# Recurrent unit: its convolution taps, gated input and scan issued as separate steps between the projection's sums, and the first four channels seven products apart

## The chip, the core and the metric

The kernel runs on one NeuronCore of a Trainium2 chip: TensorE (PE, matrix products; its weight loads are listed as PEld), VectorE (DVE), ScalarE (ACT), GpSimd (POOL) and SyncE (SP), which here only issues DMAs. Each engine works through its own list of instructions in order; between engines there are semaphores. The metric is the device time of one execution, in microseconds (us).

## The reference, cut to what matters

Two blocks follow each other on a sequence of 1024 rows of 1024 channels: the first has a spatial gate, a state-space mixer and 16 experts, the second a dilated attention beside a recurrent unit. The change is in the second block, in the recurrent unit:

```python
proj = h @ w_in                      # 1024 x 9216, split into q, k, v, gates, u, ...
u = causal_depthwise_conv(u, conv_w, conv_b)
    # y = b;  for j in range(4): y = y + u[t - j] * w[j]
y_b = (rg_lru(u, ...) * silu(g_lru)) @ w_pb

def rg_lru(u, ...):
    r = sigmoid(blocks(u) @ w_rg + b_rg)
    i = sigmoid(blocks(u) @ w_ig + b_ig)
    log_a = -8 * r * softplus(-lru_lambda)
    a = exp(log_a)
    xin = sqrt(-expm1(2 * log_a)) * (i * u)
    h[t] = a[t] * h[t-1] + xin[t]    # over the 1024 rows
```

## The kernel before, in words

The kernel is one program with a list of instructions for each engine; semaphores are written by hand. In the second block the projection of the gates, of u, and of queries and keys is made in 30 *pairs* of column tiles (`PAIRS`, p = 0 to 29). A pair takes 7 *products* (i = 0 to 6), each of 12 matmuls 128x512 (four slices of the depth, three passes of high and low parts: lines 1383 to 1385), by a scheme of seven products instead of eight quarter products. Its results are put together outside PE: ACT copies product 0 (L2390) and product 4 (L2406) out of PSUM, DVE adds products 1 (L3200), 2 (L3203), 3, 5 and 6 (L3220). Below these DVE instructions are called *sums*. The weights of a pair come by DMA (SP, L1006), POOL makes four sums of their quarters (L1297 to L1300), ACT makes the high part of each of the seven chunks (L2357) and POOL the low part (L1308).

PE may run ahead of the sums only a little: product 5 of a pair writes the bank of product 2 and waits for its sum, product 6 waits for the sum of product 3, and products 2 and 3 of the next pair wait for the sums of products 5 and 6. Product 0 waits for ACT's copy of product 4 of the pair before, product 4 for the copy of product 0.

The first 12 pairs contain the recurrent unit's input u ("lu") and its gate ("lg"). Between their products the recurrent unit runs, in 8 *channels* of 128 columns (c = 0 to 7), each on tiles of 128 columns by 1024 rows:

- *tap 0* on ACT: uc = u * w0 + b (L2446); then taps 1 to 3 on DVE (L3229 twice, L3230);
- *gate*: PE, 8 matmuls (L1853), once uc is there; then ACT: four sigmoids (L2424, L2426), a tanh (L2431), an exponential (L2432). They write the tiles ra, ii and th, of which there is one each, so the sigmoids wait for the scan of the channel before, and the tanh for the store of its result;
- *mix*: DVE ii = ii * uc (L3234), then ACT uc = ra squared (L2436);
- *gated*: DVE th = (uc + 1) * th (L3238). Tap 0 of the next channel writes uc and waits for this;
- *root*: ACT square root of th (L2451);
- *scan*: DVE ii = ii * th (L3244, below *gated input*) and the scan itself (L3245), then SP stores the result.

A function of ScalarE that is not in the table at hand is preceded by an `ACT_TABLE_LOAD`. Where a gate pair ("lg" or "GB") is complete, ACT also turns its sums into silu or sigmoid (L2416, event "act"), and SP stores them.

The order is a list `ORDER2`, which all engines walk through, each taking its own part of an event. An event of the recurrent unit is put behind so many products of the whole run: channel c's step stands behind product number `CHANNEL_AT[c]` plus the step's offset in `CHANNEL_STEPS`. Before the change, one step "conv" held tap 0 and taps 1 to 3, and one step "scan" the gated input and the scan:

```python
CHANNEL_AT = (14, 22, 30, 38, 46, 54, 63, 71)
CHANNEL_STEPS = (("conv", 0), ("gate", 5), ("mix", 7), ("gated", 8), ("root", 9), ("scan", 10))
```

Of the kernel before, what the change touches and what calls it, by code (L numbers as in the profile page):

```python
# [13 lines left out]
SEQ = 1024  # L14
# [126 lines left out]
    return sum(q % 2 == p % 2 for q in GATE_PAIRS if q < p)  # L141


CHANNEL_AT = (14, 22, 30, 38, 46, 54, 63, 71)
CHANNEL_STEPS = (("conv", 0), ("gate", 5), ("mix", 7), ("gated", 8), ("root", 9), ("scan", 10))


def product_events(p, i):
# [232 lines left out]
def build_program(nc, a, out):  # L381
    with ExitStack() as ctx:
# [453 lines left out]
        def tap(i, c):  # L836

            return cols[:, COLS["conv_w"][0] + 8 * i + c:COLS["conv_w"][0] + 8 * i + c + 1]
# [1107 lines left out]
        def _(act):  # L1946
# [433 lines left out]
            for event in ORDER2:  # L2380
# [28 lines left out]
                elif kind == "act":  # L2409
                    p = event[1]  # L2410
                    post_done.wait(act, 5 * p + 5)
                    c11_done.wait(act, p + 1)
                    func = ACT.Silu if PAIRS[p][0] in ("lg", "gatt") else ACT.Sigmoid
                    for f in range(2):
                        x = temps[p % 2][:, 2 * f:2 * f + 2]
                        last = fn(x, x, func)  # L2416
                    last.then_inc(gates_made.sem, 1)
                elif kind == "gate":
                    c = event[1]
                    scanned.wait(act, c)  # L2420
                    for h in range(2):
                        hs = slice(h * HALF, (h + 1) * HALF)
                        bank = b2.wait_full(act, ("lr", c, h))
                        fn(ra[:, hs], bank[:], ACT.Sigmoid, bias=col("b_rg", c)).then_inc(drained2["act"], 1)  # L2424
                        bank = b2.wait_full(act, ("li", c, h))
                        fn(ii[:, hs], bank[:], ACT.Sigmoid, bias=col("b_ig", c)).then_inc(drained2["act"], 1)  # L2426
                    b2.wait_drained(act, ("li", c, 1))
                    act.wait_ge(lru_s_ready, 2)
                    if c:
                        hs_stored.wait(act, 16 * c)  # L2430
                    fn(th, ra, ACT.Tanh, scale=lru_ns[:, c:c + 1])  # L2431
                    fn(ra, ra, ACT.Exp, scale=lru_s[:, c:c + 1]).then_inc(decay_made.sem, 1)  # L2432
                elif kind == "mix":
                    decay_made.wait(act, event[1] + 1)
                    ii_done.wait(act, event[1] + 1)
                    fn(uc, ra, ACT.Square).then_inc(act_to_lru, 1)  # L2436
                elif kind == "conv":
                    c = event[1]
                    p = PAIRS.index(("lu", c // 2))
                    post_done.wait(act, 5 * p + 5)  # L2440
                    c11_done.wait(act, p + 1)
                    if c:
                        act.wait_ge(lru_to_act, c)
                    else:
                        v_stored[1].wait(act, 192)
                    fn(uc, ubufs[c % 2][:, 3:3 + SEQ], ACT.Identity, scale=tap(0, c), bias=col("conv_b", c)).then_inc(  # L2446
                        tap_done.sem, 1)
                elif kind == "root":
                    c = event[1]
                    act.wait_ge(lru_to_act, c + 1)  # L2450
                    fn(th, th, ACT.Sqrt).then_inc(act_to_lru, 1)  # L2451
                elif kind == "E":
                    m_ = NT * event[1] + event[2]
                    nw = 1 + has_previous(event[1] // 2, event[2])
                    act.wait_ge(sm_ready, m_ + 1)
                    for h in range(2):
                        last = fn(SM[m_ % 2][:, h, 0:nw * P], SM[m_ % 2][:, h, 0:nw * P], ACT.Exp,
                                  bias=nmax[:, m_ % 2, h:h + 1], accum_out=Ost[:, m_ % 4, 258 + h:259 + h])
                    last.then_inc(p_ready, 1)
                elif kind == "PT":  # L2460
                    m_ = NT * event[1] + event[2]
                    nw = 1 + has_previous(event[1] // 2, event[2])
                    bank = b2.wait_full(act, event)
                    if m_ >= 2:
                        b2.wait_full(act, ("O", (m_ - 2) // NT, (m_ - 2) % NT))
                    fn(PTs[m_ % 2][:, 0:nw].rearrange("p a b c -> p (a b c)"), bank[:, 0:2 * nw * P],
                       ACT.Copy).then_inc(drained2["act"], 1)
                elif kind == "O":
                    m_ = NT * event[1] + event[2]
                    bank = b2.wait_full(act, event)  # L2470
                    fn(Ost[:, m_ % 4, 0:256], bank[:, 0:256], ACT.Copy).then_inc(drained2["act"], 1)
                elif kind == "y":
                    c = event[1]
                    hs_loaded[c // 4].wait(act, 64)
                    fn(halves(yl_hi[:, c]), yl_raw(c), ACT.Copy).then_inc(yl_high_ready, 1)
# [36 lines left out]
        def _(dve):  # L2512
# [677 lines left out]
            for event in ORDER2:  # L3190
                kind = event[0]
                if kind == "prod":
# [12 lines left out]
                    else:  # L3205
# [12 lines left out]
                        j, bank = {3: (3, 3), 5: (1, 2), 6: (2, 3)}[i]  # L3218
                        dst, x_, y_ = quarter(p, j, v5 if i == 3 else u2, psum[bank])
                        tt2(dst, y_, x_, ALU.add).then_inc(post_done.sem, 1)  # L3220
                elif kind == "conv":
                    c = event[1]
                    p = PAIRS.index(("lu", c // 2))
                    post_done.wait(dve, 5 * p + 5)
                    c11_done.wait(dve, p + 1)
                    tap_done.wait(dve, c + 1)
                    x = ubufs[c % 2]
                    for i in (1, 2):
                        step(stt(uc, x[:, 3 - i:3 - i + SEQ], tap(i, c), uc, ALU.mult, ALU.add))  # L3229
                    stt(uc, x[:, 0:SEQ], tap(3, c), uc, ALU.mult, ALU.add).then_inc(uc_ready, 1)  # L3230
                    dve.wait_ge(uc_ready, c + 1)
                elif kind == "mix":
                    b2.wait_drained(dve, ("li", event[1], 1))
                    tt2(ii, ii, uc, ALU.mult).then_inc(ii_done.sem, 1)  # L3234
                elif kind == "gated":
                    c = event[1]
                    dve.wait_ge(act_to_lru, 1 + 2 * c + 1)
                    stt(th, uc, 1.0, th, ALU.add, ALU.mult).then_inc(lru_to_act, 1)  # L3238
                    dve.wait_ge(lru_to_act, c + 1)
                elif kind == "scan":  # L3240
                    c = event[1]
                    dve.wait_ge(act_to_lru, 1 + 2 * c + 2)
                    ii_done.wait(dve, c + 1)
                    step(tt2(ii, ii, th, ALU.mult))  # L3244
                    v.tensor_tensor_scan(th, ra, ii, 0.0, ALU.mult, ALU.add).then_inc(scanned.sem, 1)  # L3245
                elif kind == "S":
                    u, tt = event[1:]
                    m_ = NT * u + tt
                    nw = 1 + has_previous(u // 2, tt)
                    if m_ >= 2:  # L3250
                        b2.wait_full(dve, ("PT", (m_ - 2) // NT, (m_ - 2) % NT))
                    bank = b2.wait_full(dve, event)
                    mask = mask_both if nw == 2 else (mask_pair if u >= 4 else mask_cur)
                    sm = SM[m_ % 2][:, :, 0:nw * P]
                    stt(sm, bank[:, 0:2 * nw * P].rearrange("p (h k) -> p h k", h=2), HEAD_DIM ** -0.5,
                        mask.unsqueeze(1).to_broadcast([P, 2, nw * P]), ALU.mult, ALU.add).then_inc(drained2["dve"], 1)
                    b2.wait_drained(dve, event)
                    if m_ >= 4:
                        dve.wait_ge(o_stored[m_ % 4], 16 * (m_ // 4))
                    row_max = Ost[:, m_ % 4, 256:258]  # L3260
                    step(v.tensor_reduce(row_max, sm, AX_X, ALU.max))
                    ts(nmax[:, m_ % 2, :], row_max, -1.0, None, ALU.mult).then_inc(sm_ready, 1)
                elif kind == "ymul":
                    j = event[1]
                    u = j // 3
                    y_loaded.wait(dve, 32 * (j + 1))
                    tt2(temps[u % 2][:, 1], temps[u % 2][:, 1], temps[1 - u % 2][:, 1], ALU.mult).then_inc(yl_made.sem, 1)
                elif kind == "y" and event[1] < 4:
                    c = event[1]
                    dve.wait_ge(yl_high_ready, c + 5)  # L3270
                    tt2(yl_lo(c), yl_raw(c), halves(yl_hi[:, c]).bitcast(F32), ALU.subtract).then_inc(yl_near_split.sem, 1)
# [192 lines left out]
```

## Time and profile before

| what | value |
|---|---|
| three runs | 2787.45, 2793.78 (median) and 2794.75 us |
| the profiled execution | 2791.3 us, span 2789.5 us |
| PE busy | 2719.2 us, 97% of the span |
| DVE, ACT, POOL busy | 66%, 54%, 37% |
| granted TensorE clock, mean over the span | 0.994 |
| the 12 pairs of the recurrent unit | from 1839.0 to 2121.7 us of the span |

How to read it: a wait in square brackets in a row of the timeline is the idle time in front of that instruction, and what ended it. PE's busy time is modelled from starts and lengths of pipelined matmuls, so the distance between starts tells more than the busy share. The granted clock is 1.00 at the upper of its two levels (2.4 GHz) and half of that at the lower (1.2 GHz); a mean over a stretch lies between.

### The profile page before, as it was taken

How to read it: one execution, taken by the hardware profiler on the slowest of the kernel's cores; microseconds unless marked ns; L12 is line 12 of the kernel's file. 1: busy time of each engine (PE TensorE's matmuls, PEld its weight loads, DVE VectorE, ACT ScalarE, POOL GpSimd, SP SyncE). 2: the span in 40 equal slices, each digit the busy share in tenths (PEclk: the TensorE clock that was granted, in tenths of full speed). 3: DMA queues.
4: the chain of work that ended last, by engine and by line, in shares of the span. 5: the costliest groups of instructions: out<-in, count | busy, mean ns of one | idle time of the engine just before them, and what ended most of it. 6: DMA issues, size and time to landing. Idle time of an engine off the chain costs nothing.

```text
span 2789.5 us, 35655 instructions
## 1 busy us (share of the span) xinstructions
PE 2719.2 (97%) x12846; PEld 2232.7 (80%) x12846; DVE 1842.3 (66%) x1987; ACT 1511.7 (54%) x1869; POOL 1027.9 (37%) x506
## 2 busy tenths in 40 slices
PE   7999999999999999999999999999989999998999
PEld 6887888568888888888888887986768888887777
DVE  8972113988888888888888886815564334445662
ACT  5231004467777777777777766226664444444021
POOL 0012222012222222222222242847788556564530
PEclk9999999999999999999999999999999999999999
DMA  5021114599999999999999993422223333337341
GB/s 168 31 69 38 38 53 160 196 397 403 381 383 382 383 382 384 381 382 384 382 383 380 383 346 120 146 95 73 80 90 119 121 118 124 123 129 259 122 181 61
DMA packets 168539, 615.80 MB, mean 221 GB/s; under 512 B 21185, under 2 KB 47825, under 8 KB 135409
## 3 DMA queue, kind: packets, MB, share of 16 engines
q1 hardware_dynamic: 162672, 593.23, 56.4%
q0 software_dynamic: 5328, 20.07, 2.6%
q8 instruction: 68, 1.11, 0.2%
q10 hardware_dynamic: 434, 1.08, 0.1%
q14 instruction: 37, 0.30, 0.0%
HBM read 551.30 MB, written 61.97 MB: 220 GB/s over the span
## 4 chain that ended last, share of the span: by engine, by line
PE 83%; DVE 11%; ACT 2%; issue 2%; POOL 1%; DMA 1%; SPq 0%; DVEq 0%; ACTq 0%; POOLq 0%
PE bank L1717 23%; PE bank L1383 17%; PE bank L1385 17%; PE bank L1384 17%; PE bank L1730 2%; PE bank L1886 1%; PE bank L1863 1%; DVE buffer L3229 1%; PE bank L1853 1%; DVE buffer L3304 1%; PE bank L1874 1%; PE bank L1780 0%; DVE buffer L3230 0%; PE bank L1739 0%; DVE heT_lo L3045 0%
## 5 line engine op out<-in xcount | busy, mean ns | idle before, releaser
L2995 DVE TENSOR_TENSOR slots_lo<-buffer,slots_hi 128x2048 fp32r<-128x2048 f32 x383 | 849.4, 2294 | 101.3 <-ACT slots_hi L2225 101.3
L2225 ACT ACTIVATE slots_hi<-buffer 128x2048 fp32r<-128x2048 f32 x384 | 709.2, 1951 | 41.9 <-PE bank L1717 25.3
L1267 POOL DMA_INDIRECT xacc<-buffer x15 | 276.3, 18422 | 617.4 <-ACT buffer L2293 617.4
L1308 POOL TENSOR_TENSOR w_lo_set<-buffer,w_hi 128x512 fp32r<-128x512 f32 x210 | 303.0, 1473 | 127.3 <-ACT w_hi L2357 126.0
L1717 PE MATMUL bank<-slots_hi,xsT_hi 128*128 128x512 f32 x960 | 256.8, 389 | 3.7 <-DVE xsT_lo L3013 3.7
L1717 PE MATMUL bank<-slots_hi,xsT_lo 128*128 128x512 f32 x960 | 257.4, 390 | 0.0
L1717 PE MATMUL bank<-slots_lo,xsT_hi 128*128 128x512 f32 x960 | 257.3, 390 | 0.0
L1717 PEld LDWEIGHTS bank<-slots_hi,xsT_hi 128*128 128x128 f32 x960 | 180.4, 188 | 41.4 <-issue 3.9
L1717 PEld LDWEIGHTS bank<-slots_hi,xsT_lo 128*128 128x128 f32 x960 | 180.8, 188 | 37.6
L1717 PEld LDWEIGHTS bank<-slots_lo,xsT_hi 128*128 128x128 f32 x960 | 180.5, 188 | 37.6
L1383 PE MATMUL bank<-slots_hi,heT_hi 128*128 128x512 f32 x512 | 202.4, 395 | 3.1 <-DVE heT_lo L3045 3.1
L1383 PE MATMUL bank<-t_hi,w_hi 128*128 128x512 f32 x480 | 195.6, 408 | 7.1 <-DVE buffer L3220 7.1
L1384 PE MATMUL bank<-slots_lo,heT_hi 128*128 128x512 f32 x512 | 199.6, 390 | 0.0
L1385 PE MATMUL bank<-slots_hi,heT_lo 128*128 128x512 f32 x512 | 199.4, 389 | 0.0
L1385 PE MATMUL bank<-t_hi,w_lo_set 128*128 128x512 f32 x480 | 188.7, 393 | 0.0
L1384 PE MATMUL bank<-t_lo,w_hi 128*128 128x512 f32 x480 | 188.4, 393 | 0.0
L3220 DVE TENSOR_TENSOR buffer<-bank,buffer 128x512 f32<-128x512 f32 x90 | 71.9, 802 | 163.3 <-PE bank L1385 162.7
L2357 ACT ACTIVATE w_hi<-buffer 128x512 fp32r<-128x512 f32 x210 | 120.8, 624 | 91.7 <-POOL buffer L1300 60.7
L1383 PE MATMUL bank<-hT_hi,w_hi 128*128 128x512 f32 x360 | 146.1, 406 | 10.3 <-DVE buffer L3203 9.1
L1384 PE MATMUL bank<-hT_lo,w_hi 128*128 128x512 f32 x360 | 141.8, 394 | 0.0
L1385 PE MATMUL bank<-hT_hi,w_lo_set 128*128 128x512 f32 x360 | 141.6, 393 | 0.0
L2052 ACT ACTIVATE buffer<-bank,buffer 128x512 f32<-128x512 f32 x32 | 22.1, 690 | 195.1 <-PE bank L1385 195.1
(539 smaller groups left out, 5611.7 us busy)
## 6 DMA issues: line engine op xcount, KB each, us to landing
buffer<-in_w_gate SPq DMA_DIRECT2D x128, 1024.0 KB, 7.7
buffer<-in_w_up SPq DMA_DIRECT2D x128, 1024.0 KB, 4.8
buffer<-in_w_down SPq DMA_DIRECT2D x128, 1024.0 KB, 8.0
buffer<-in_wstream SPq DMA_DIRECT2D x154, 512.0 KB, 4.3
gd<-buffer SPq DMA_DIRECT2D x28, 512.0 KB, 3.9
buffer<-gd SPq DMA_DIRECT2D x20, 512.0 KB, 6.4
buffer<-in_x SPq DMA_DIRECT2D x16, 512.0 KB, 8.3
od<-buffer SPq DMA_DIRECT2D x48, 130.0 KB, 1.9
```

What stands on the lines that cost most here:

```text
L1267: nc.gpsimd.indirect_dma_start(out=xacc, out_offset=bass.IndirectOffsetOnAxis(ap=idx_scatter, axis=0), in_=ys, in_offset=None, compute_op= ...
L1308: nc.gpsimd.tensor_tensor(lo, chunk_raw[p % 2][i], hi.bitcast(F32), ALU.subtract).then_inc(chunk_split.sem, 1)
L1383: mm(bank, lhs[0], rhs[0], start=first, stop=False, skip_group_check=goes_on)
L1384: mm(bank, lhs[0], rhs[1], start=False, stop=False, skip_group_check=goes_on)
L1385: return mm(bank, lhs[1], rhs[0], start=False, stop=last, skip_group_check=goes_on)
L1717: last = mm(psum[first_bank + c][:], x[:, k, :], w_[:, c * HALF:(c + 1) * HALF], start=(k == 0 and x is xsT_hi and w_ is w[0]), stop=(k == ...
L1730: last = mm(psum[4 + c][:], x[:, KD - 1, :], w_[:, c * HALF:(c + 1) * HALF], start=False, stop=x is xsT_lo)
L1853: mm(bank[:], rgig[c][:, j, :], uc[:, h * HALF:(h + 1) * HALF], start=True, stop=True).then_inc(full2, 1)
L2225: fn(slots_hi[:, n_ % NH, :], slots[n_ % NS], ACT.Copy).then_inc(slot_high_ready, 1)
L2357: fn(w_hi[n_ % 8], chunk_raw[p % 2][i], ACT.Copy).then_inc(chunk_high.sem, 1)
L2995: tt2(slots_lo[:, place_of(n_), :], slots[n_ % NS], slots_hi[:, n_ % NH, :].bitcast(F32), ALU.subtract).then_inc(slot_split, 1)
L3220: tt2(dst, y_, x_, ALU.add).then_inc(post_done.sem, 1)
```

## The change

The step "conv" becomes four, "tap0" on ACT and "tap1", "tap2", "tap3" on DVE, one product apart. The step "scan" becomes two, "gatedin" (offset 11) and "scan" (offset 12); before, both stood at offset 10. The gate stays at offset 5, mix at 7, gated at 8, root at 9. The starting points of channels 1 to 5 go from 22, 30, 38, 46, 54 to 21, 28, 35, 43, 51; channels 0, 6 and 7 stay at 14, 63 and 71. DVE no longer waits by itself for the sums of the pair before the taps (tap 0 on ACT does). Nothing else is changed; behind this part all lines of the kernel stand one number higher.

```diff
-CHANNEL_AT = (14, 22, 30, 38, 46, 54, 63, 71)
-CHANNEL_STEPS = (("conv", 0), ("gate", 5), ("mix", 7), ("gated", 8), ("root", 9), ("scan", 10))
+CHANNEL_AT = (14, 21, 28, 35, 43, 51, 63, 71)
+CHANNEL_STEPS = (("tap0", 0), ("tap1", 1), ("tap2", 2), ("tap3", 3), ("gate", 5), ("mix", 7), ("gated", 8), ("root", 9),
+                 ("gatedin", 11), ("scan", 12))
...
-                elif kind == "conv":
+                elif kind == "tap0":
                     c = event[1]
...
-                elif kind == "conv":
-                    c = event[1]
-                    p = PAIRS.index(("lu", c // 2))
-                    post_done.wait(dve, 5 * p + 5)
-                    c11_done.wait(dve, p + 1)
-                    tap_done.wait(dve, c + 1)
-                    x = ubufs[c % 2]
-                    for i in (1, 2):
-                        step(stt(uc, x[:, 3 - i:3 - i + SEQ], tap(i, c), uc, ALU.mult, ALU.add))
-                    stt(uc, x[:, 0:SEQ], tap(3, c), uc, ALU.mult, ALU.add).then_inc(uc_ready, 1)
-                    dve.wait_ge(uc_ready, c + 1)
+                elif kind in ("tap1", "tap2", "tap3"):
+                    c, i = event[1], int(kind[3])
+                    if i == 1:
+                        tap_done.wait(dve, c + 1)
+                    tap_made = stt(uc, ubufs[c % 2][:, 3 - i:3 - i + SEQ], tap(i, c), uc, ALU.mult, ALU.add)
+                    if i < 3:
+                        step(tap_made)
+                    else:
+                        tap_made.then_inc(uc_ready, 1)
+                        dve.wait_ge(uc_ready, c + 1)
...
-                elif kind == "scan":
+                elif kind == "gatedin":
                     c = event[1]
                     dve.wait_ge(act_to_lru, 1 + 2 * c + 2)
                     ii_done.wait(dve, c + 1)
                     step(tt2(ii, ii, th, ALU.mult))
+                elif kind == "scan":
+                    c = event[1]
                     v.tensor_tensor_scan(th, ra, ii, 0.0, ALU.mult, ALU.add).then_inc(scanned.sem, 1)
```

On DVE, around pair 3, from the mix of channel 0 to the scan of channel 0, the order before is this (L3234 mix, L3238 gated, L3229 and L3230 the taps of channel 1, L3200, L3203 and L3220 the sums, L3244 gated input, L3245 scan):

```order
L3234 TENSOR_TENSOR buffer<-buffer 128x1024
L3238 SCALAR_TENSOR_TENSOR buffer<-buffer 128x1024
L3229 SCALAR_TENSOR_TENSOR buffer<-buffer 128x1024 x2
L3230 SCALAR_TENSOR_TENSOR buffer<-buffer 128x1024
L3200 TENSOR_TENSOR buffer<-bank,buffer 128x512
L3203 TENSOR_TENSOR buffer<-bank,buffer 128x512
L3244 TENSOR_TENSOR buffer<-buffer 128x1024
L3245 SCALAR_TENSOR_TENSOR buffer<-buffer 128x1024
```

The same place in the changed kernel (L3226 is each of the taps, L3247 the scan, the sums are L3201, L3204 and L3221):

```order
L3234 TENSOR_TENSOR buffer<-buffer 128x1024
L3238 SCALAR_TENSOR_TENSOR buffer<-buffer 128x1024
L3226 SCALAR_TENSOR_TENSOR buffer<-buffer 128x1024
L3201 TENSOR_TENSOR buffer<-bank,buffer 128x512
L3226 SCALAR_TENSOR_TENSOR buffer<-buffer 128x1024
L3204 TENSOR_TENSOR buffer<-bank,buffer 128x512
L3226 SCALAR_TENSOR_TENSOR buffer<-buffer 128x1024
L3221 TENSOR_TENSOR buffer<-bank,buffer 128x512
L3244 TENSOR_TENSOR buffer<-buffer 128x1024
L3247 SCALAR_TENSOR_TENSOR buffer<-buffer 128x1024
```

The sums of products 1, 2 and 3 now stand between the taps, the sum of product 3 ahead of the gated input instead of behind the scan; the gated input and the scan still follow all three taps.

On ACT, at the same place, from the square of channel 0 (L2436) to the root of channel 0 (L2451), before (L2390 copy of product 0, L2416 silu of a gate pair, L2446 tap 0 of channel 1):

```order
L2436 ACTIVATE buffer<-buffer 128x1024
L2390 ACTIVATE buffer<-bank 128x512
L2416 ACT_TABLE_LOAD
L2416 ACTIVATE buffer<-buffer 128x2x512 x2
L2446 ACTIVATE buffer<-buffer 128x1024
L2451 ACT_TABLE_LOAD
L2451 ACTIVATE buffer<-buffer 128x1024
```

And in the changed kernel, all lines one higher:

```order
L2437 ACTIVATE buffer<-buffer 128x1024
L2447 ACTIVATE buffer<-buffer 128x1024
L2391 ACTIVATE buffer<-bank 128x512
L2417 ACT_TABLE_LOAD
L2417 ACTIVATE buffer<-buffer 128x2x512 x2
L2452 ACT_TABLE_LOAD
L2452 ACTIVATE buffer<-buffer 128x1024
```

Tap 0 of channel 1 has moved ahead of the copy and the silu; it still stands behind the square, and it still needs the gated step of channel 0 from DVE.

## Rows read from the trace of the kernel before

**Rows 1.** The page: busy time of the engines, and the chain by engine.

```profile
PE 2719.2 (97%) x12846; PEld 2232.7 (80%) x12846; DVE 1842.3 (66%) x1987; ACT 1511.7 (54%) x1869; POOL 1027.9 (37%) x506
...
PE 83%; DVE 11%; ACT 2%; issue 2%; POOL 1%; DMA 1%; SPq 0%; DVEq 0%; ACTq 0%; POOLq 0%
```

**Rows 2.** Waits, 1840 to 2140 us: engine, line, releaser: total, times, longest (us).

```profile
ACT w_hi L2357 <- POOL buffer L1300: 31.2, 7, 10.1
...
PE bank L1383 <- DVE buffer L3203: 9.1, 3, 3.8
...
PE bank L1383 <- DVE buffer L3220: 7.1, 2, 4.5
...
PE bank L1383 <- ACT buffer L2406: 1.2, 1, 1.2
```

**Rows 3.** Timeline of PE: start, length, engine, line, operation, count, [wait].

```profile
1839.04 0.40 PE L1383 MATMUL bank<-hT_hi,w_hi 128*128 128x512 f32 x1
...
1890.73 3.60 PE L1853 MATMUL bank<-buffer 128*128 128x512 f32 x8
...
1894.40 0.39 PE L1384 MATMUL bank<-hT_lo,w_hi 128*128 128x512 f32 x1
...
2065.60 3.59 PE L1853 MATMUL bank<-buffer 128*128 128x512 f32 x8
...
2121.72 0.39 PE L1383 MATMUL bank<-hT_hi,w_hi 128*128 128x512 f32 x1
```

**Rows 4.** Windows: length, busy PE, PEld, DVE, ACT, POOL, granted clock, DMA share, GB/s.

```profile
1839.00:2121.70 282.70, 265.32 (x1073) 206.17 (x1072) 151.90 (x117) 175.41 (x226) 213.74 (x129) 0.97 0.25 90
```

**Rows 5.** Timeline of DVE, channel 0 to 1, at 1902 to 1922 us.

```profile
1902.86 2.30 DVE L3238 SCALAR_TENSOR_TENSOR buffer<-buffer 128x1024 f32<-128x1024 f32 x1 [1.19 <-ACT buffer L2436]
1907.90 4.36 DVE L3229 SCALAR_TENSOR_TENSOR buffer<-buffer 128x1024 f32<-128x1024 f32 x2 [2.74 <-ACT buffer L2446]
1912.29 2.20 DVE L3230 SCALAR_TENSOR_TENSOR buffer<-buffer 128x1024 f32<-128x1024 f32 x1
...
1915.25 0.69 DVE L3203 TENSOR_TENSOR buffer<-bank,buffer 128x512 f32<-128x512 f32 x1
1915.98 1.97 DVE L3244 TENSOR_TENSOR buffer<-buffer 128x1024 f32<-128x1024 f32 x1
1917.98 3.27 DVE L3245 TENSOR_TENSOR_SCAN buffer<-buffer 128x1024 f32<-128x1024 f32 x1
```

**Rows 6.** Timeline of ACT, gate of channel 1, at 1919 to 1930 us.

```profile
1919.95 1.28 ACT L2424 ACT_TABLE_LOAD   x1 [3.31 <-PE bank L1853]
...
1923.99 1.15 ACT L2431 ACTIVATE buffer<-buffer 128x1024 f32<-128x1024 f32 x1 [0.29 <-DMA hsd<-buffer]
...
1927.50 0.61 ACT L2357 ACTIVATE w_hi<-buffer 128x512 fp32r<-128x512 f32 x1
1928.03 0.57 ACT L2390 ACTIVATE buffer<-bank 128x512 f32<-128x512 f32 x1
1928.50 1.05 ACT L2436 ACTIVATE buffer<-buffer 128x1024 f32<-128x1024 f32 x1
```

**Rows 7.** Groups by line and form, 1840 to 2140 us: count | busy, mean ns | idle.

```profile
L2416 ACT ACTIVATE buffer<-buffer 128x1024 f32<-128x1024 f32 x16 | 16.1, 1053 | 5.4 <-DVE buffer L3220 5.4
...
L2446 ACT ACTIVATE buffer<-buffer 128x1024 f32<-128x1024 f32 x8 | 9.9, 1240 | 9.4 <-DVE buffer L3238 6.6 <-DVE buffer L3220 2.8
...
L2424 ACT ACT_TABLE_LOAD x7 | 9.0, 1283 | 14.0 <-PE bank L1853 14.0
```

**Rows 8.** Single lines, taps 1 and 2 and POOL's low parts: shortest/median/longest ns.

```profile
L3229 DVE SCALAR_TENSOR_TENSOR buffer<-buffer x16: 1283/2058/2207, 1879.5 to 2086.2; 128x1024 f32<-128x1024 f32 x16
...
L1308 POOL TENSOR_TENSOR w_lo_set<-buffer,w_hi x210: 1267/1297/3275, 1799.8 to 2516.1; 128x512 fp32r<-128x512 f32 x105
```

**Rows 9.** Timeline of DVE, first taps of channels 3 and 7.

```profile
1964.77 3.52 DVE L3229 SCALAR_TENSOR_TENSOR buffer<-buffer 128x1024 f32<-128x1024 f32 x2 [1.49 <-ACT buffer L2446]
...
2084.62 3.74 DVE L3229 SCALAR_TENSOR_TENSOR buffer<-buffer 128x1024 f32<-128x1024 f32 x2 [3.36 <-ACT buffer L2446]
```

## The prediction

> **What bounds the kernel now.** I read the page first: PE is busy for 97% of the span and carries 83% of the chain that ended last [rows 1]. Time can be won or lost only where PE waits or runs at the lower clock. Then the waits of the stretch with the recurrent unit: PE waits six times, 9.1 + 7.1 us for sums of DVE and 1.2 us for a copy of ACT, 17.4 us in all [rows 2]. The timeline of PE gives what the stretch would take without them. From the first product to gate 0 there are 19 products in 1890.73 - 1839.04 = 51.69 us, 2.72 us each. A gate takes 3.44 us: the second matmul behind gate 0 starts at 1894.40, such matmuls are 2.72/12 = 0.23 us apart, so the product began in effect at 1894.17 [rows 3]. 84 products and 8 gates are 228.5 + 27.5 = 256.0 us, and the stretch takes 2121.72 - 1839.04 = 282.7 us: **26.7 us are lost in it**. 17.4 are the waits; the granted clock of 0.97 over 282.7 us [rows 4] is some 8.5 us more, behind the longer waits; about 1 us is refilling. So 26.7 us, just under 1%, is the most that this change can win.
>
> Who is late? The chain runs from the gated step over tap 0 on ACT (DVE idles 2.74 us for it) through three taps in one piece, 1907.90 to 1914.49, and the sums stand behind them [rows 5]. The taps block the sums, and PE waits for those.
>
> **The change part by part.** *What it removes.* With a product's sum between any two taps no sum is late by more than a tap (2.2 us) or the scan (3.27 us) [rows 5], and PE can be two products (5.4 us) ahead of the sums of products 2 and 3. I cost the six waits for sums and the copy at nothing: -17.4 us, with most of the clock and refilling behind them. No instruction is added on DVE; on ACT it is one table load of 1.28 us, since gate 4 no longer follows a sigmoid of a gate pair (today seven loads for eight gates [rows 7]).
>
> *What it puts in their place.* The channels form a loop: tap 0 of the next needs the gated step, gated input and scan stand behind the three taps on DVE, the sigmoids of the next gate need the scan, the gated step needs those. The loop now has a whole product's turn less on PE to fit into. Its length, from the start of one gated step to the next, for channels 1 to 3:
>
> - gated 2.30 [rows 5], then 1.49 until the first tap can start, the best handing over through tap 0 (1.24 of it ACT) [rows 7, 9];
> - tap 1 2.18, sum 0.69, tap 2 2.18, sum 0.69, tap 3 2.20 [rows 5]: 7.94. Here uc is there, 11.73 after the gated step began;
> - sum 0.69, gated input 1.97, scan 3.27 [rows 5]: 5.93;
> - ACT from the table load to the square, 1919.95 to 1928.50, 8.55, less the 0.29 wait for the store, with three high parts of 0.53 in place of one and a copy of 0.47: 8.85. The square adds 1.1 with the step over to DVE [rows 6]: 9.95.
>
> Together **27.6 us**. PE's work from gate to gate is 7 products and a gate, 19.04 + 3.44 = 22.5 us. So PE will arrive at gates 2 and 3 before uc is there. From tap 0 to the end of root ACT needs some 7.5 us (tap 0 1.24, copy 0.5, two table loads of 1.28, three passes of 1.05 [rows 6, 7]) and is done ahead of tap 3, so root is not in the loop. On DVE tap 1 stands 1.5 us with the sums of products 1 and 2 behind it; product 5, which needs the latter, comes behind the gate that is waited for anyway. The tanh waits for the store of the scan, which lands 1923.99 - 1921.25 = 2.7 us behind it [rows 5, 6]; table load and sigmoids cover that. The eight stores of the scan move on SP by up to two products, but the weights' loads stand behind the last product of a pair, later still.
>
> The waits, gate by gate:
>
> - gate 1: the gated step of channel 0 starts at 1902.86 as now, uc at +11.73 = 1914.6; PE arrives at 1890.73 + 3.44 + 19.04 = 1913.2: 1.4;
> - gates 2 and 3: 27.6 - 22.5 = 5.1 each;
> - gate 4: 8 products, 25.2 us of PE. With the start at 43 instead of 42 the gated input of channel 3 falls between taps 2 and 3 of channel 4. From uc to the next gated step 15.9 (5.93 + 9.95), from there 11.73 + 1.97 = 13.7: 29.6, wait 4.4;
> - gate 5: the scan, then ACT with a copy and the pass over a gate pair (1.28 + 2 x 1.0 [rows 7]) in place of two high parts, 12.6 with the square, so 15.9; then 13.0 (one sum fewer): 28.9, wait 3.7;
> - gate 6: 12 products, 36.1 us of PE: none;
> - gate 7: today the first tap of channel 7 starts 2084.62 - 2065.60 = 19.0 behind gate 6 [rows 3, 9], and nothing ahead of it moves. Two taps 3.74, two sums 1.38, gated input 1.97, tap 3 2.2: uc at 28.3, PE at 25.2, wait 3.1.
>
> Sum 22.8 us. Of the clock: a lower clock behind gates 1 to 5 only uses up time in which PE would wait again, since the sigmoids wait for the scan, 6 us behind uc, and not for the gate. Only behind gate 7 does it count, with the mean of today, 8.5/6 = 1.4. Lost in the stretch: 24.2 instead of 26.7. **The waits move from the sums to the gates; 2.5 us are won.** Behind the stretch nothing is touched.
>
> 2791.3 - 2.5 = 2788.8 on the profiled execution. That lies 2.5 us below the median of the three runs; from the median it would be 2791.3. I say **2790**.
>
> *Bounds.* A tap took 1.28 us at least and 2.21 at most, POOL's low part between 1.27 and 3.28 [rows 8]; I read this as the two hindering each other. No row shows a tap between two sums. If all five long DVE steps ran at 1.28, the loop would be 23.1; at 2.2 it is as above. I take the long values: the gated input behind a sum, in rows 5, took 1.97, and POOL is busy 213.7 of 282.7 us [rows 4].
>
> The Trainium skill, "SBUF — State Buffer", section "Who interferes with whom", says why: a DVE instruction with two inputs in SBUF and a GpSimd instruction that reads SBUF take turns on one shared pair of ports, as an exclusive lock. By that rule POOL would use the 0.69 us of a sum, which reads PSUM, and the tap behind it would wait only for the rest of POOL's instruction: 1.28 + 1.27 - 0.69 = 1.86 instead of 2.2, an estimate that makes the waits some 4 us fewer and the time 2786. The 1.97 behind a sum lies between the two; the longer value stays in the sum.
>
> **The rivals.** *Faster: the loop is shorter than PE's work.* Taps that stand apart meet POOL less often. With half of the five steps' excess gone the loop is 25.4; waits 0 + 2 x 2.9 + 2.1 + 1.5 + 1.9 = 11.3, with the clock 12.7 lost, so 2791.3 - 14.0 = 2777. With all of it gone nearly nothing is lost: 2791.3 - 25 = 2766. For it: the 1.28 [rows 8]. Against: the mean tap of today, also in pieces that start after an idle DVE [rows 9], and POOL's load.
>
> *Slower: ACT waits for POOL inside the loop.* ACT's high parts stand ahead of the next gate's sigmoids and wait for POOL's sums of the weights, today 31.2 us in seven waits, at most 10.1 [rows 2]. Between the start of tap 0 and the end of the scan lie 1.49 + 7.94 + 5.93 = 15.4 us, of which ACT works about 10; so up to 5 us of such a wait are covered, and the mean of 4.5 is. DVE's taps now run in the first three products of a pair, when the weights land and POOL starts on them; if that stretches the wait to 8 us, the 3 beyond the cover are in the loop at gates 2, 3, 4, 5 and 7: +15, less the 2.5 won, 2791.3 + 12.5 = 2804. It decides from a wait of 5 us on. Against: POOL is slowed at present in the same way.
>
> *Same by another road:* the waits for sums stay, since the sums are late behind gated and scan. Each then costs under 1 us, and the loop bounds the stretch all the same: 2790 to 2793.
>
> **How the numbers follow.** What a measurement here can tell from no change is 0.3%, 8.4 us. The forecast, with the same by another road, has 0.77: waits moved, between 2784 and 2798 (the loop by 1 us either way at five gates, and the spread of the runs). Faster rival 0.14, slower rival 0.09. The range from 2779 to 2802 takes in part of both. Faster by over 0.3% 0.14, within 0.77, slower 0.09.
>
> **What would show it.** Right: in the waits of PE the sums of the DVE nearly vanish, and instead five or six waits of 1 to 5 us stand in front of the gate's matmuls, released by the third tap; the gates come 27 to 28 us apart for channels 1 to 3; gate 6 is not waited for; pair 12 starts within 3 us of 2121. The means of taps stay near 2 us. Wrong: gates 23 to 25 us apart with short taps (faster), or ACT's wait for POOL's last sum well over 5 us in the mean, and gates over 30 us apart (slower).

## The result, and the profile after

The changed kernel takes **2776.32 us** (median of four runs, 2773.47 to 2777.49), the kernel before 2793.66 us in its four. The ratio is 0.9941, with a 95% interval from 0.9924 to 0.9958. The medians lie 17.3 us apart and the ratio stands for some 16.5 us, where 3.8 us less than the median of before (1.3 us less than the profiled execution) was forecast. The time lies below the range of the prediction, near the 2777 of its "faster" rival. The profiled execution took 2775.7 us, its span 2773.9 us in place of 2789.5.

PE is now busy for 98% of the span, with the work of the other engines unchanged [rows 1]. The page's first line:

```profile
PE 2714.0 (98%) x12846; PEld 2229.2 (80%) x12846; DVE 1841.0 (66%) x1987; ACT 1511.3 (54%) x1870; POOL 1031.1 (37%) x506
```

The waits from 1840 to 2140 us, which reaches 34 us past the end of the stretch, columns as in [rows 2]:

```profile
ACT w_hi L2358 <- POOL buffer L1301: 48.0, 12, 9.7
...
PE bank L1854 <- DVE buffer L3226: 6.9, 5, 2.5
```

The six waits for sums and a copy, 17.4 us, are gone; in their place PE waits five times in front of a gate's matmuls, for the third tap, 6.9 us in all. This is the move that was forecast, at a third of the size. PE's timeline shows the ends of the stretch, and gates 2 and 3, answering [rows 3]:

```profile
1841.29 0.40 PE L1384 MATMUL bank<-hT_hi,w_hi 128*128 128x512 f32 x1
...
1939.47 3.70 PE L1854 MATMUL bank<-buffer 128*128 128x512 f32 x8 [1.25 <-DVE buffer L3226]
...
1963.50 3.70 PE L1854 MATMUL bank<-buffer 128*128 128x512 f32 x8 [1.27 <-DVE buffer L3226]
...
2105.74 0.39 PE L1384 MATMUL bank<-hT_hi,w_hi 128*128 128x512 f32 x1
```

The 12 pairs take 2105.74 - 1841.29 = **264.45 us**, before 282.68: 18.2 us less, and 8.4 above the work of 256.0, of which the waits are 6.9. (The stretch begins 2.25 us later than before, in work that the change doesn't touch; so the span is only 15.6 us shorter.) Gates 2 and 3 stand 1963.50 - 1939.47 = 24.0 us apart, where 27.6 was forecast. And the clock, in the window of the stretch (columns as in [rows 4]), is 1.00 where it was 0.97. Of the 18.2 us, 10.5 are waits of PE that are gone, and up to 8.5 are the clock; a lower clock in the time of a wait counts in both.

```profile
1841.30:2105.70 264.40, 257.54 (x1073) 200.94 (x1072) 143.24 (x117) 176.32 (x227) 214.88 (x130) 1.00 0.26 95
```

Why the loop is 24.0: DVE's timeline from one gated step (L3238) to the next, answering [rows 5], with the taps L3226, the sums L3201, L3204 and L3221, gated input L3244 and scan L3247:

```profile
1929.78 1.68 DVE L3238 SCALAR_TENSOR_TENSOR buffer<-buffer 128x1024 f32<-128x1024 f32 x1 [3.29 <-ACT buffer L2437]
1932.91 2.03 DVE L3226 SCALAR_TENSOR_TENSOR buffer<-buffer 128x1024 f32<-128x1024 f32 x1 [1.47 <-ACT buffer L2447]
1934.98 0.69 DVE L3201 TENSOR_TENSOR buffer<-bank,buffer 128x512 f32<-128x512 f32 x1
1935.70 1.48 DVE L3226 SCALAR_TENSOR_TENSOR buffer<-buffer 128x1024 f32<-128x1024 f32 x1
1937.22 0.69 DVE L3204 TENSOR_TENSOR buffer<-bank,buffer 128x512 f32<-128x512 f32 x1
1937.94 1.47 DVE L3226 SCALAR_TENSOR_TENSOR buffer<-buffer 128x1024 f32<-128x1024 f32 x1
1939.45 0.69 DVE L3221 TENSOR_TENSOR buffer<-bank,buffer 128x512 f32<-128x512 f32 x1
1940.06 1.57 DVE L3244 TENSOR_TENSOR buffer<-buffer 128x1024 f32<-128x1024 f32 x1
1941.66 3.25 DVE L3247 TENSOR_TENSOR_SCAN buffer<-buffer 128x1024 f32<-128x1024 f32 x1
...
1953.80 1.68 DVE L3238 SCALAR_TENSOR_TENSOR buffer<-buffer 128x1024 f32<-128x1024 f32 x1 [3.31 <-ACT buffer L2437]
```

Three taps with two sums between them take 1932.91 to 1939.41, 6.50 us; three taps alone took 6.6 before [rows 5]. The sums have become free. Here is POOL at the same time: the last three of its four sums of weights take one turn of 2.24 us each (start to start), as long as a tap with its sum on DVE.

```profile
1933.94 2.16 POOL L1299 TENSOR_TENSOR buffer<-buffer 128x512 f32<-128x512 f32 x1
1936.18 2.16 POOL L1300 TENSOR_TENSOR buffer<-buffer 128x512 f32<-128x512 f32 x1
1938.41 2.13 POOL L1301 TENSOR_TENSOR buffer<-buffer 128x512 f32<-128x512 f32 x1
```

The other half of the loop, ACT from the table load to the square, answering [rows 6]:

```profile
1942.75 1.28 ACT L2425 ACT_TABLE_LOAD   x1
1944.94 0.69 ACT L2425 ACTIVATE buffer<-bank,buffer 128x512 f32<-128x512 f32 x1 [0.91 <-DVE buffer L3247]
...
1947.65 1.15 ACT L2432 ACTIVATE buffer<-buffer 128x1024 f32<-128x1024 f32 x1 [0.28 <-DMA hsd<-buffer]
...
1951.16 1.66 ACT L2358 ACTIVATE w_hi<-buffer 128x512 fp32r<-128x512 f32 x3
1952.72 1.04 ACT L2437 ACTIVATE buffer<-buffer 128x1024 f32<-128x1024 f32 x1
```

The table load runs while the scan does: it ends 0.91 us ahead of the first sigmoid, which is what waits for the scan. In the prediction it stood behind the scan.

The longest wait, 2.49 us at gate 4, has a further part. In the turn before it the tanh (L2432) waited 2.03 us for the store of the scan, against 0.28 in the turn above:

```profile
1973.43 1.16 ACT L2432 ACTIVATE buffer<-buffer 128x1024 f32<-128x1024 f32 x1 [2.03 <-DMA hsd<-buffer]
```

```profile
1979.58 1.68 DVE L3238 SCALAR_TENSOR_TENSOR buffer<-buffer 128x1024 f32<-128x1024 f32 x1 [5.05 <-ACT buffer L2437]
```

From gated step to gated step this turn is 1979.58 - 1953.80 = 25.8 us, 1.8 more than 24.0, and 1.75 us is what the store came later. Why it came later no run here tests.

### The profile page after: what moved, and what is told of

It reads as the page before. It is cut to its first block, busy times and chain, and to the rows that moved or that the text cites. A ratio compares the mean times of both kernels' runs of the same rounds, so it can differ in the third digit from the quotient of the medians.

```text
span 2773.9 us, 35650 instructions
## 1 busy us (share of the span) xinstructions
PE 2714.0 (98%) x12846; PEld 2229.2 (80%) x12846; DVE 1841.0 (66%) x1987; ACT 1511.3 (54%) x1870; POOL 1031.1 (37%) x506
## 3 DMA queue, kind: packets, MB, share of 16 engines
q10 hardware_dynamic: 434, 1.08, 0.1%
## 4 chain that ended last, share of the span: by engine, by line
PE 81%; DVE 10%; ACT 3%; issue 3%; DMA 2%; POOL 1%; SPq 0%; ACTq 0%; DVEq 0%; POOLq 0%
PE bank L1718 23%; PE bank L1384 17%; PE bank L1386 17%; PE bank L1385 17%; PE bank L1731 2%; PE bank L1887 1%; DVE buffer L3226 1%; PE bank L1864 1%; DVE buffer L3306 1%; PE bank L1875 1%; PE bank L1740 0%; DVE buffer L3247 0%; DMA hsd<-buffer 0%; POOL w_lo_set L1309 0%; DVE heT_lo L3046 0%
## 5 line engine op out<-in xcount | busy, mean ns | idle before, releaser
L2226 ACT ACTIVATE slots_hi<-buffer 128x2048 fp32r<-128x2048 f32 x384 | 708.8, 1950 | 40.6 <-PE bank L1718 25.4
L3221 DVE TENSOR_TENSOR buffer<-bank,buffer 128x512 f32<-128x512 f32 x90 | 72.4, 804 | 163.9 <-PE bank L1386 163.3
L2358 ACT ACTIVATE w_hi<-buffer 128x512 fp32r<-128x512 f32 x210 | 120.7, 624 | 94.7 <-POOL buffer L1301 72.8
```

Source lines behind the costliest of these rows:

```text
L2226: fn(slots_hi[:, n_ % NH, :], slots[n_ % NS], ACT.Copy).then_inc(slot_high_ready, 1)
L2358: fn(w_hi[n_ % 8], chunk_raw[p % 2][i], ACT.Copy).then_inc(chunk_high.sem, 1)
```

## The experiments

Theory A: the recurrent loop sets the pace, and it fell to 24.0 us because sums between taps fit into POOL's turns. Rival B: the closer channels win by themselves. Rival C: PE waits at the gates because DVE is busy at large. The diffs show only the entries that change. The numbers to compare are the length of the stretch (264.45 us in the changed kernel) and the distances of the gates; the edits are against the changed kernel. Channels 1 and 3 can't be put back alone, since the sum of product 3 of the next "lu" pair overwrites the tile that their taps still read. Nor can the old single convolution step stand at the close places: DVE would wait in it for tap 0, which waits for the gated step behind it in DVE's own list. Neither was tried; the parts were taken out one by one instead.

**Taps in one piece.**

```diff
-("tap1", 1), ("tap2", 2), ("tap3", 3)
+("tap1", 1), ("tap2", 1), ("tap3", 1)
```

> The changed kernel with taps 1 to 3 in one piece again (all at offset 1), everything else as changed, the close channels too. Theory A (the recurrent loop sets the pace, and sums between taps run in POOL's turns, so that taps there take 1.5 us instead of 2.2): taps go back to 2.2 us, the three sums stand behind them, gates 26 to 27 us apart instead of 24.0, and the stretch of 12 pairs takes 8 to 14 us more than the 264.5 us of the changed kernel; time 2785 to 2790. Rival B (the gain comes from the closer channels alone): stretch within 2 us of 264.5, time 2776 +- 3.

Measured: 2780.21 us, ratio to before 0.9955 (0.9938 to 0.9971); stretch 269.11 us, 4.7 more, with gates 2 and 3 25.3 us apart. DVE's timeline in it:

```profile
1933.97 6.46 DVE L3226 SCALAR_TENSOR_TENSOR buffer<-buffer 128x1024 f32<-128x1024 f32 x3 [1.46 <-ACT buffer L2447]
1940.46 0.69 DVE L3201 TENSOR_TENSOR buffer<-bank,buffer 128x512 f32<-128x512 f32 x1
1941.18 0.69 DVE L3204 TENSOR_TENSOR buffer<-bank,buffer 128x512 f32<-128x512 f32 x1
1941.91 0.69 DVE L3221 TENSOR_TENSOR buffer<-bank,buffer 128x512 f32<-128x512 f32 x1
```

Three taps in one piece take 6.46 us, as long as three with two sums in between (6.50); the sums then come on top, and the loop grows by 25.3 - 24.0 = 1.3 us, near the two sums' 1.4. That bears out A in its mechanism, at about half the size expected. B alone doesn't fit (it allowed 2 us), but most of the gain survives: 282.68 - 269.11 = 13.6 of the 18.2 us. The 4.7 us themselves are not longer waits at the gates, which fell from 6.9 to 3.6 us. PE waits for sums again, which stand behind three taps, and the clock is 0.99:

```profile
PE bank L1384 <- DVE buffer L3204: 5.2, 2, 3.3
PE bank L1854 <- DVE buffer L3226: 3.6, 2, 2.6
```

```profile
1841.00:2110.00 269.00, 260.27 (x1073) 202.59 (x1072) 149.15 (x117) 176.52 (x227) 213.84 (x130) 0.99 0.26 93
```

**One more pass inside the loop, and one outside.**

```diff
 # inside: ahead of the gated input
+step(ts(th, th, 1.0, None, ALU.mult))
 step(tt2(ii, ii, th, ALU.mult))
```

> The changed kernel with one more DVE pass (th times 1.0, 128x1024) ahead of each gated input, that is inside the loop. Theory A: where PE waits for the third tap now (gates 2, 3, 4, 5, 7) the wait grows by the length of the pass, about 0.6 to 1.3 us each; stretch longer by 4 to 7 us. Rival C (PE waits at the gates because DVE is busy at large, not for the loop): the same growth as in the next run, where the same pass stands elsewhere.

```diff
 # outside: ahead of the mix
+step(ts(ii, ii, 1.0, None, ALU.mult))
 tt2(ii, ii, uc, ALU.mult).then_inc(ii_done.sem, 1)
```

> The changed kernel with one more DVE pass (ii times 1.0, 128x1024) ahead of each mix, in DVE's idle time behind the gate. Theory A: it is not in the loop, stretch within 1.5 us of 264.5. Rival C: as many us longer as with the pass inside the loop, 4 to 7.

Inside the loop: one run, 2790.21 us, stretch 278.86, 14.4 more. The pass takes 1.03 us in the timeline, and the gated input behind it 2.17 instead of 1.57; gates 2 and 3 stand 25.7 apart, 1.7 more, just these two. The waits and the window:

```profile
PE bank L1854 <- DVE buffer L3226: 13.2, 4, 4.5
```

```profile
1840.90:2119.80 278.90, 265.67 (x1074) 204.04 (x1073) 151.96 (x125) 177.00 (x227) 217.18 (x130) 0.96 0.25 90
```

The waits grow by 6.3 us, inside the range; the stretch by more than twice the 4 to 7 expected, since the clock was 0.96 besides. I had left the clock out. Outside the loop: one run, 2778.18 us, stretch 268.66, 4.2 more, above the 1.5 expected; the waits are 9.2 us. Gates 2 and 3 stand 24.0 apart as before, but a wait of 1.57 us is new at gate 1: channel 0's mix is ahead of the loop's first turn, and there the pass counts once. The steady loop doesn't feel it. At gate 7 the clock fell too (0.99 in the stretch): the gate's matmuls took 5.40 us, in the changed kernel 3.70.

```profile
2081.89 5.40 PE L1854 MATMUL bank<-buffer 128*128 128x512 f32 x8 [2.17 <-DVE buffer L3226]
```

That tells against C: the like work cost 1.7 us a turn in one place and nothing in the other.

**POOL without reading.** Its low parts in the 12 pairs, and its sums of weights in all of these but the first, are replaced by fills. So the kernel leaves out POOL's arithmetic on the weights there.

```diff
-nc.gpsimd.tensor_tensor(lo, chunk_raw[p % 2][i], hi.bitcast(F32), ALU.subtract)...
+nc.gpsimd.memset(lo.bitcast(F32), 0.0)...   # and the four sums of a pair likewise
```

> The changed kernel with POOL's sums of weights and its low parts in the 12 pairs replaced by fills with zero (left out: POOL's arithmetic on the weights there), so that POOL reads no SBUF. Theory A with the shared pair of ports as its cause: all taps near 1.28 us (now 1.48 to 2.03), gated 1.3 and gated input 1.3, the loop 2 us shorter, no waits in front of gates 1 to 3, stretch 257 to 260 us. If POOL's instructions as such are the cause, or only the DVE's own order, taps stay at 1.5 to 2.0 and the gates at 24 us.

Measured, one run: 2767.86 us, stretch 256.15 us, that is the work of 256.0 and nothing else; PE waits nowhere in it. The taps' group and the window:

```profile
L3234 DVE SCALAR_TENSOR_TENSOR buffer<-buffer 128x1024 f32<-128x1024 f32 x24 | 30.8, 1284 | 8.8 <-ACT buffer L2455 8.3
```

```profile
1841.30:2097.50 256.20, 256.20 (x1073) 201.36 (x1073) 119.07 (x117) 177.19 (x227) 76.43 (x130) 1.00 0.27 98
```

All 24 taps (L3234 here) take 1.28 us, against 1.71 in the mean after the change and 1.96 before (16 at 1.853 and 8 at 2.186). Nor does a fill at the same time lengthen them; 11 of the 24 overlap one, as here:

```profile
1930.36 1.28 DVE L3234 SCALAR_TENSOR_TENSOR buffer<-buffer 128x1024 f32<-128x1024 f32 x1 [1.47 <-ACT buffer L2455]
```

```profile
1931.03 0.53 POOL L1301 MEMSET buffer<- 128x512 f32 x1
```

So it is POOL's reading that lengthens them, not the place in DVE's list. The run takes away a second thing too: POOL is busy 76 us instead of 215, and ACT's waits for its sums within the stretch fall from 38.4 to 5.1 us. It shows the common limit, not the share of the taps alone.

**Tap 0 behind the copy and the silu again.**

```diff
-("tap0", 0), ("tap1", 1)
+("tap0", 1), ("tap1", 1)
```

> The changed kernel with tap 0 at offset 1, that is behind ACT's copy and the pass over a gate pair again, as before the change, all else as changed. Theory A: in pairs with such a pass (those of channels 1, 3 and 7) tap 0 comes some 3 us later; the loop grows by 2 to 3 us there and the stretch by 5 to 9 us. If this place on ACT is of no weight, the stretch stays within 1.5 us of 264.5.

Measured, one run: 2782.42 us, stretch 272.40, 7.9 more, in the range that A gave (5 to 9). Gates 2 to 3 are 25.4 us apart, 1.4 more, where 2 to 3 were expected; gate 7 comes 29.4 behind gate 6, in the changed kernel 26.9. The clock is 0.99 here.

```profile
PE bank L1854 <- DVE buffer L3226: 11.8, 6, 2.9
...
PE bank L1384 <- DVE buffer L3204: 0.8, 1, 0.8
```

**Both back: the convolution in one piece with tap 0 behind the copy again, the close channels and the later scan as changed.**

```diff
-("tap0", 0), ("tap1", 1), ("tap2", 2), ("tap3", 3)
+("tap0", 1), ("tap1", 1), ("tap2", 1), ("tap3", 1)
```

> The changed kernel with taps 1 to 3 in one piece and tap 0 behind ACT's copy and the pass over a gate pair, that is with the whole convolution as before the change; the close channels, gated input at 11 and scan at 12 as changed. Alone, the one cost 4.7 us of the stretch, the other 8.0. Theory A: they add up or a little less, stretch 274 to 279 us, waits in front of sums again as before the change, and the clock falls behind waits of 2.6 us or more; what is left of the 18.2 us is the later scan. If the gain had come from the close channels, the stretch would stay below 270.

Measured, one run: 2788.14 us beside 2787.51 of the kernel before on the same chip; stretch 278.41 us, clock 0.98.

```profile
PE bank L1854 <- DVE buffer L3226: 7.6, 3, 3.9
PE bank L1384 <- DVE buffer L3204: 5.2, 2, 4.6
PE bank L1384 <- DVE buffer L3221: 2.7, 1, 2.7
```

The waits for sums are back. The two parts cost 4.7 and 7.9 us alone and 14.0 together, more than their sum of 12.6, so each covers some of the other. With the close channels all in place the time is within the spread of the kernel before (2787.45 to 2794.75), and in the stretch 4.3 of 18.2 us are left: B falls. One thing is not as it was before the change: the convolution stands four products ahead of its gate, and stood five ahead. How much of the 14.0 us this is, no run separates. The clock fell with the two longest waits (3.9 and 4.6 us), not with the 2.7, so the 2.6 us of the expectation is not borne out.

**Gated input and scan early.**

```diff
-("gatedin", 11), ("scan", 12)
+("gatedin", 10), ("scan", 10)
```

> The changed kernel with gated input and scan both at offset 10 as before the change; with the close channels they then stand ahead of the third tap of the next channel. Theory A: the third tap is later by gated input and scan, 1.6 + 3.3 us, and by the wait of DVE for root; the waits in front of gates grow by 3 to 5 us each, sums are late again, stretch 280 to 295 us (that is as long as before the change, 282.7). If only the order of the taps counts: within 3 us of 264.5.

Measured, one run: 2808.44 us, stretch 295.65, some 31 us more and just over the range; six waits at gates, 27.8 us, clock 0.95. No sum is waited for, against the expectation. With the close channels the scan has to stand behind the third tap; the new offsets are not a choice apart from the rest.

**Channels 4 and 5 apart.**

```diff
-CHANNEL_AT = (14, 21, 28, 35, 43, 51, 63, 71)
+CHANNEL_AT = (14, 21, 28, 35, 46, 54, 63, 71)
```

> The changed kernel with channels 4 and 5 at 46 and 54 as before the change, channels 0 to 3 and all steps as changed. Theory A: PE has 3 products more up to gate 4, so the 2.49 us there go; gate 5 eight products behind it, near 26 us of loop against 25.2, a wait of 1 us or less; gate 6 nine products behind gate 5, no wait. Stretch 261 to 264. If closeness itself is what won (rival B): stretch 3 us or more longer than 264.5.

Measured, one run: 2773.46 us, stretch 264.98. Gates 4 and 5 aren't waited for any more, but gate 6 is, 1.89 us, and a copy of ACT's 1.31 us: 6.9 us of waits again. The expectation of 261 to 264 missed by 1 us; gate 6 had been thought free. For these two channels closeness neither wins nor costs.

**The gate one product later.** If the loop is only 1.5 us too long, one product of slack should cover it.

```diff
-("gate", 5)
+("gate", 6)
```

> The changed kernel with the gate one product later (offset 6 in place of 5), so that PE has one product of 2.7 us more between the third tap and the gate's matmuls. Theory A: the loop of gates 1 to 3 stays at 24.0 us against 22.5 us of PE, so the lateness of 1.25 us at gate 2 and twice that at gate 3 is covered, at gates 4 and 7 mostly too; waits in front of gates from 6.9 to 2 us or less, stretch 258 to 261 us in place of 264.5, time 2770 to 2773. Rival (a later gate makes the whole loop later, since the sigmoids come later): gates 24 us apart with the same waits one product later, stretch 264 or more.

Measured: **2766.72 us** (four runs, 2764.49 to 2768.29), ratio to before 0.9916 (0.9899 to 0.9932): the best of all. The stretch takes 257.36 us, 1.4 above its work; one wait is left:

```profile
PE bank L1854 <- DVE buffer L3226: 0.2, 1, 0.2
```

It is better than expected, since the loop itself got shorter. ACT's sigmoids now come behind two of the three high parts that stood in the loop; one is left (L2358):

```profile
1949.72 0.61 ACT L2358 ACTIVATE w_hi<-buffer 128x512 fp32r<-128x512 f32 x1
1950.24 1.04 ACT L2437 ACTIVATE buffer<-buffer 128x1024 f32<-128x1024 f32 x1
```

```profile
1928.37 1.47 DVE L3238 SCALAR_TENSOR_TENSOR buffer<-buffer 128x1024 f32<-128x1024 f32 x1 [1.95 <-ACT buffer L2437]
...
1951.31 1.48 DVE L3238 SCALAR_TENSOR_TENSOR buffer<-buffer 128x1024 f32<-128x1024 f32 x1 [1.92 <-ACT buffer L2437]
```

From gated step to gated step it is 22.9 us, 1.1 less, and the gates run at PE's own 22.5 us. That the loop would stay at 24.0 was wrong; so was the rival. In part the gain may be chance: the wait for the store ahead of gate 4, 2.03 us in the changed kernel, is 0.29 in this trace.

## Why the prediction was wrong

*The bound* was right: 26.7 us lost in the stretch, and a kernel that loses nothing there (POOL without reading) takes the 256 us worked out from two distances in PE's timeline.

*What it removes* was right: the waits for sums went to nothing.

*What it puts in their place* was right in kind: waits at gates 2, 3, 4, 5 and 7, released by the third tap, none at gate 6. The one forecast for gate 1 (1.4) did not come. Beside the waits 1.5 us are lost, which the sum had at nothing.

**The step that failed is the length of the loop, 27.6 us, where 24.0 was measured.** Term by term, with the rows of the result:

| term | forecast | measured | |
|---|---|---|---|
| gated step | 2.30 | 1.68 | forecast from channel 0, which is 2.30 here too |
| over tap 0 to tap 1 | 1.49 | 1.45 | |
| three taps, two sums | 7.94 | 6.50 | sums in POOL's turns |
| sum, gated input, scan | 5.93 | 5.50 | gated input 1.57 |
| table load to square (after the change: end of scan to square) | 8.85 | 7.81 | table load beside the scan |
| square to gated step | 1.10 | 1.08 | |
| together | 27.61 | 24.02 | |

At 22.5 us of PE per turn a loop of 24.0 leaves 1.5 us a gate instead of 5.1, and 1.25 and 1.27 were measured. The waits came to 6.9 us instead of 22.8.

Two errors make up 2.5 of the 3.6 us. The first is 1.44 us: I added a sum's 0.69 us to taps of 2.2 us, that is, I counted POOL's part of a turn twice. The rule of the Trainium skill was weighed at this place ("SBUF — State Buffer", section "Who interferes with whom": a DVE instruction with two inputs in SBUF and a GpSimd instruction that reads SBUF contend for one shared pair of ports, an exclusive lock), and the row of 1.97 us was preferred. The runs agree with the rule: taps of 1.28 us when POOL doesn't read, turns of 2.24 us when both want the ports, and sums from PSUM that cost nothing in between. The estimate by the rule, 1.86 a tap, was still too long; 1.48 was measured behind a sum. The second is 1.04 us: I put the table load behind the scan, though the rows showed it beside: it started at 1919.95, the scan ended at 1917.98 + 3.27 = 1921.25 [rows 5, 6]. The remaining 1.1 us are mainly the gated step and the gated input, for which I took single rows of 2.30 and 1.97 us; 1.68 and 1.57 were measured. One term was wrong the other way: "table load and sigmoids cover" the store of the scan, which put it at nothing, and 1.75 us of the turn to gate 4 was this store.

*The clock* was costed at 1.4 us; nothing of it was lost. What decides it stays open. The length of a wait alone does not: with the pass outside the loop it fell at the wait of 2.17 us at gate 7, and in the changed kernel not at that of 2.49.

*The rivals.* The faster one, a loop shorter than forecast because taps apart meet POOL less, is what happened in kind; it had 0.14. That its 2777 was met to a microsecond is in part luck. It had worked out a loop of 25.4 and 11.3 us of waits; 24.0 and 6.9 were measured, and the stretch began 2.25 us later than before. Nor did taps merely meet POOL less: a tap with its sum lasts as long as a tap did. The slower one did not come: ACT waited longer for POOL's sums (38.4 us in ten waits within the stretch after 28.0 in six), but at gates 2 and 3 the waits were covered: the first sigmoid still waits 0.9 us for the scan behind them. The third, waits for sums that stay, did not come either.

## What to carry to other kernels

Where work of one channel loops through several engines, add up the loop from start to start, and read from the trace which parts already run beside others before adding them; a time taken from a back-to-back piece is not the time of the same instruction spread out. Between instructions that another engine's reading lengthens, put work that this reading doesn't lengthen: it may cost nothing. And where a loop is a little longer than the work it is hidden behind, move the consumer later by one unit and take other work out of the loop before shortening the loop itself: here one offset shortened the stretch by 7 us more.

## What was not expected of the hardware

- Three 128x1024 taps of DVE took 6.46 us in one piece beside a reading POOL, and 6.50 us with two sums from PSUM of 0.69 us each in between; 1.28 us each where POOL only fills.
- The table load of ACT ran ahead of the instruction it serves, 1.28 us in which that instruction's input (the scan) was still being made.
- Waits of PE of up to 2.49 us went with a granted clock of 1.00 over the stretch, but with a pass outside the loop one of 2.17 us was followed by the lower clock (0.99); with four waits of up to 4.5 us (one more pass in the loop) it was 0.96, with six of up to 6.6 us (scan early) 0.95, at the lower level (1.2 GHz) for part of the stretch. So a wait at a gate can cost more than itself.
- The store of a scan made the tanh wait 2.03 us in one turn and 0.28 in another of the same trace.
